# A decoder layer on one core: first weight units loaded in column parts, and the squares of two later norms added on GpSimd

## The chip, the cores and the metric

The kernel runs on one core of a Trainium2 chip. The metric is the device time of the whole program in microseconds, the median of the runs shown. Five engines have queues of their own and meet only at semaphores: TensorE (PE, the matmuls), VectorE (DVE), ScalarE (ACT), GpSimd (POOL) and SyncE (SP), which here only starts transfers. "PEld" is TensorE's weight load.

## The reference

One layer of a decoder for 512 prompt tokens and 32 sample tokens (T = 544 columns), width 1024, all in float32. Three blocks add to x: a SwiGLU block, a mixer (a gated linear memory and an attention over a paged cache) and a second SwiGLU block. Before each stands an RMSNorm over the 1024 rows:

```python
def rmsnorm(x, g):
    y = x * lax.rsqrt(jnp.mean(x * x, axis=-1, keepdims=True) + EPS)
    return y * g

f1 = swiglu(rmsnorm(x, norm_ffn1_pre), w_ffn1_gu, w_ffn1_down)
x = x + 0.5 * rmsnorm(f1, norm_ffn1_post)
mix, state = mixer(rmsnorm(x, norm_mix_pre), ...)      # starts with h @ w_in
x = x + rmsnorm(mix, norm_mix_post)
f2 = swiglu(rmsnorm(x, norm_ffn2_pre), w_ffn2_gu, w_ffn2_down)
x = x + 0.5 * rmsnorm(f2, norm_ffn2_post)
```

## The kernel before

x lies transposed, as 8 tiles of 128 rows by 544 columns (`x[:, k, :]`). A weight unit is 128 output columns of a weight matrix: 8 tiles of 128x128, one for each tile of x, 512 KB. Every product of a gate/up or input unit is made three times, because float32 is split in two parts that TensorE takes at its fast rate: ACT casts to the high part (`whi`, `xhi`), DVE subtracts it from the raw value for the low part (`wlo`, `xlo`), and PE adds high by high, high by low and low by high. With two halves of 272 columns that makes 6 matmuls for one tile of one unit.

The stages run in the order gu1, dn1, in, out, gu2, dn2. Three of them begin with a norm of x: f1pre before gu1, mpre before in, f2pre before gu2. The norm's factor is applied after the product, so PE can begin as soon as the first tile of x is split. `first_three` (line 932) is that beginning: three weight units are multiplied together, step by step with the tiles of x as they come; `x_split` counts the steps that DVE has finished. f1pre has 8 steps of a whole tile (544 columns). mpre and f2pre have 12 (`PARTS`): the first half (272 columns) of tiles 0 to 3, the second half of tiles 0 to 3, then tiles 4 to 7 whole. In both, x is updated on the way, and `norm_in` makes one step s out of this:

- DVE: `tmp` = y * `rpost` (line 2477), x = x + `tmp` (2462); ACT: `xhi` (1711), then the square `sq` (1716); DVE: `xlo` (2486), then the square is added to `accq` (2494 and 2497).
- DVE's order is tmp of s, `xlo` of s - 1, x of s, add of s - 1. ACT's is `xhi` of s, `sq` of s.
- `sq` has two buffers: ACT waits with the square of step s until that of s - 2 is added (`sq_added`). Steps 5 and 7 (`SUMMED`) are added by PE itself (line 907).
- At the end PE multiplies `accq` by ones (`sum_squares`, 897), which gives the sum over the rows.

In mpre and f2pre, PE adds behind its very first step the other half of the norm just ended (`sum_half`, 914), which waits for two DVE adds (`add_half`, 2451).

In gu1 the raw weight units land in `raw` (two slots), and unit 1 goes through slot 1, unit 2 through slot 0 again. Until the first product is ready, PE multiplies `ones` by itself 24 times (1173). SP issues all transfers of the start. GpSimd clears `rows` when dn1's last unit is used (3475 and 3476), starts the page transfers of the attention, and later makes small copies (3495) and head norms (3524, 3527). It does nothing in f2pre.

Of the kernel before, what the change touches and what calls it, by code (L numbers as in the profile page):

```python
# [18 lines left out]
ACT = mybir.ActivationFunctionType  # L19
# [140 lines left out]
def layer(nc, xT, w_gu1, w_dn1, w_in, w_out, w_gu2, w_dn2, w_pair, w_uv, vecs_d, consts_d, c0, m0_d, pages_d,  # L160
# [5 lines left out]
    with ExitStack() as ctx:  # L166
# [66 lines left out]
        H_AT = cursor[0]  # L233
        hid = put("h", [P, KF, T])
# [6 lines left out]
        w4lo = [at("w4_lo0", [P, KD // 2 * P], RT_AT, F32R), put("w4_lo1", [P, KD // 2 * P], F32R)]  # L241

# [143 lines left out]
        vecs_landed, x_landed, c_landed = sem("vecs_landed"), [sem(f"x_landed{i}") for i in range(4)], sem("c_landed")  # L386
# [237 lines left out]
        def _(sp):  # L624
# [239 lines left out]
        def _(pe):  # L864
# [72 lines left out]
            def first_three(name, norm):  # L937
# [43 lines left out]
                third = 5 if norm == "f1pre" else 2  # L981
                for s in range(2, third):
                    ready(s)
                    step(0, s)
                    step(1, s)
# [3 lines left out]
                for s in range(third):  # L989
# [3 lines left out]
                for s in range(third, n + 3):  # L993
# [178 lines left out]
            for _ in range(24):  # L1172
# [475 lines left out]
        def _(act):  # L1648
# [49 lines left out]

            def norm_in(norm, gain, second_half=None):

                name = dict(f1pre="gu1", mpre="in", f2pre="gu2")[norm]
                for s, (k, cols) in enumerate(STEPS[norm]):
# [4 lines left out]
                    if norm == "f1pre":  # L1707
                        act.wait_ge(x_landed[k // 2], 16)
                    else:
                        act.wait_ge(x_new, X_NEW[norm] + s + 1)  # L1710
# [9 lines left out]
                    if s == (4 if norm == "f1pre" else 1):  # L1720
                        hi_of_first(name, 2)
# [268 lines left out]

            nc.scalar.preload_act_table_set(LOG_EXP)
            act.wait_ge(setup, 1)
            hi_of_first("gu1", 0)
            hi_of_first("gu1", 1)
            act.wait_ge(vecs_landed, 16)
            norm_in("f1pre", V_F1PRE)
# [394 lines left out]
        def _(dve):  # L2391
# [62 lines left out]
            def norm_in(norm, gain, fresh=None):  # L2454

                name = dict(f1pre="gu1", mpre="in", f2pre="gu2")[norm]
# [9 lines left out]
                for s in range(len(steps) + 1):  # L2466
                    new = s < len(steps) and fresh is not None
# [14 lines left out]
                    if s:  # L2482
                        k, cols = steps[s - 1]
                        n = SQ_ADDED[norm] + s - 1
# [6 lines left out]
                        if s - 1 not in SUMMED[norm]:  # L2491
                            dve.wait_ge(sq_written, SQ[norm] + s)
                            if k == 0:
                                ins = nc.vector.tensor_copy(accq[:, cols], sq[:, n % 2, cols])
                            else:
# [3 lines left out]
                    if fresh is None:  # L2499
                        if s == 5:  # L2500
# [1142 lines left out]
```

## Time and profile before

| | |
|---|---|
| time before, median of 3 runs | 1311.47 us (1311.44 to 1312.65) |
| the profiled execution's own time | 1312.67 us |
| its span, first to last instruction | 1311.0 us |
| PE busy | 1287.2 us, 98% |
| DVE busy | 966.7 us, 74% |
| ACT busy | 608.1 us, 46% |
| POOL busy | 115.4 us, 9% |
| mean granted TensorE clock | 0.997 |

1.67 us of the profiled execution lie outside its span. An engine's busy share is a mean over stages that have different limits; a busy PE is not a PE at its peak rate, since neighbouring matmuls overlap. The rows below come from the page, the waits, the chain of waits, the timeline and tables of stretches.

### The profile page before, as it was taken

To read this page: it belongs to the slowest core of one execution; us is meant where nothing else is said; L and a number is where in the kernel's file an instruction comes from. 1 tells how busy PE (TensorE), PEld (TensorE's weight loads), DVE (VectorE), ACT (ScalarE), POOL (GpSimd) and SP (SyncE) were. 2 spreads that over 40 slices of the span, in tenths; PEclk is the share of its full clock that TensorE was granted. 3 is DMA by queue.
4 is the path that set the end of the run, shared out by engine and by line. 5 is a ranking of instruction groups with operands and counts; after the bars stand their busy time and mean duration, and the time that the engine had idled before them with its cause. 6 is when DMAs were issued, how large, how long until landed. Compare 5 with 4: busy or idle time off the path is not lost.

```text
span 1311.0 us, 30461 instructions
## 1 busy us (share of the span) xinstructions
PE 1287.2 (98%) x11605; PEld 1242.4 (95%) x11605; DVE 966.7 (74%) x1858; ACT 608.1 (46%) x1154; POOL 115.4 (9%) x223
## 2 busy tenths in 40 slices
PE   9999999999999999999999999999999999999997
PEld 8999999999999989898999888989899999999996
DVE  5999999885588684655555666574899999988556
ACT  5445555653356254444445223334644555465323
POOL 0000000000002103443450000000000000000000
PEclk9999999999999999999999999999999999999999
DMA  4333323232245737877886322415232233332322
GB/s 157 106 107 109 107 98 124 96 98 95 75 186 185 228 109 220 245 231 237 240 250 234 126 87 107 163 42 213 100 130 97 101 106 114 109 106 97 95 83 103
DMA packets 93402, 180.85 MB, mean 138 GB/s; under 512 B 12681, under 2 KB 55690, under 8 KB 91210
## 3 DMA queue, kind: packets, MB, share of 16 engines
q1 hardware_dynamic: 73434, 157.79, 35.7%
q0 software_dynamic: 6144, 12.60, 3.4%
q10 hardware_dynamic: 13680, 8.53, 2.2%
q8 instruction: 93, 1.52, 0.5%
q14 instruction: 51, 0.42, 0.1%
HBM read 162.29 MB, written 16.57 MB: 136 GB/s over the span
## 4 chain that ended last, share of the span: by engine, by line
PE 85%; DVE 9%; ACT 2%; issue 2%; DMA 1%; ACTq 0%; SPq 0%; DVEq 0%
PE acc L1126 21%; PE acc L1212 17%; PE acc L1048 12%; PE acc L885 7%; PE bank_a L1126 6%; PE acc L1072 4%; PE acc L957 2%; PE bank_a L1313 2%; PE acc L1327 1%; PE bank_a L1282 1%; PE acc L1381 1%; PE acc L1349 1%; DMA w_raw<-in_w_gu 1%; PE acc L1103 1%; PE acc L1353 1%
## 5 line engine op out<-in xcount | busy, mean ns | idle before, releaser
L1126 PE MATMUL acc<-x_forms,pair_w 128*128 128x272 f32 x1728 | 273.1, 288 | 0.0
L1126 PEld LDWEIGHTS acc<-x_forms,pair_w 128*128 128x128 f32 x1728 | 244.3, 188 | 0.0
L1212 PE MATMUL acc<-x_hi,w_hi 128*128 128x272 f32 x656 | 197.7, 301 | 0.2 <-DVE gt L2883 0.2
L1212 PE MATMUL acc<-x_hi,w_lo 128*128 128x272 f32 x656 | 190.6, 291 | 0.0
L1212 PE MATMUL acc<-x_lo,w_hi 128*128 128x272 f32 x656 | 190.0, 290 | 0.0
L2408 DVE TENSOR_TENSOR w_lo<-w_raw,w_hi 128x1024 fp32r<-128x1024 f32 (+1 forms) x92 | 108.2, 1176 | 107.3 <-ACT w_hi L1661 107.0
L1661 ACT ACTIVATE w_hi<-w_raw 128x1024 fp32r<-128x1024 f32 (+1 forms) x92 | 93.0, 1018 | 106.5 <-PE acc L1212 36.9
L1212 PEld LDWEIGHTS acc<-x_hi,w_hi 128*128 128x128 f32 x656 | 123.6, 188 | 4.2 <-issue 2.4
L1212 PEld LDWEIGHTS acc<-x_lo,w_hi 128*128 128x128 f32 x656 | 123.7, 189 | 1.8 <-issue 0.7
L1212 PEld LDWEIGHTS acc<-x_hi,w_lo 128*128 128x128 f32 x656 | 123.4, 188 | 1.2 <-issue 0.7
L519 POOL DMA_DIRECT2D pg<-in_lat x192 | 103.1, 537 | 207.3 <-PE acc L1381 104.4
L1126 PE MATMUL acc<-x_r,pair_w 128*128 128x272 f32 x384 | 110.6, 288 | 0.0
L2515 DVE TENSOR_TENSOR pair_w<-w_pair,pair_w 128x512 fp32r<-128x512 f32 x128 | 88.3, 690 | 22.9 <-ACT pair_w L1766 19.6
L1048 PE MATMUL acc<-h_hi,w_hi 128*128 128x272 f32 x448 | 97.2, 288 | 0.4 <-DVE w_lo L2408 0.4
L1048 PE MATMUL acc<-h_hi,w_lo 128*128 128x272 f32 x448 | 96.8, 288 | 0.0
L1048 PE MATMUL acc<-h_lo,w_hi 128*128 128x272 f32 x448 | 96.7, 287 | 0.0
L1766 ACT ACTIVATE pair_w<-w_pair 128x512 fp32r<-128x512 f32 x128 | 80.2, 628 | 33.8 <-PE acc L1126 23.3
L1766 ACT ACTIVATE pair_w<-pair_s 128x512 fp32r<-128x512 f32 x96 | 60.3, 632 | 72.6 <-DVE pair_s L2546 32.5
L1126 PE MATMUL bank_a<-x_forms,pair_w 128*128 128x272 f32 x576 | 80.4, 289 | 0.0
L1126 PEld LDWEIGHTS bank_a<-x_forms,pair_w 128*128 128x128 f32 x576 | 75.5, 188 | 0.0
L1048 PEld LDWEIGHTS acc<-h_hi,w_hi 128*128 128x128 f32 x448 | 71.6, 188 | 0.8 <-issue 0.8
L1126 PEld LDWEIGHTS acc<-x_r,pair_w 128*128 128x128 f32 x384 | 72.3, 188 | 0.0
(466 smaller groups left out, 2882.0 us busy)
## 6 DMA issues: line engine op xcount, KB each, us to landing
w_pair<-in_w_gu SPq DMA_DIRECT2D x68, 512.0 KB, 4.3
w_raw<-in_w_in SPq DMA_DIRECT2D x44, 512.0 KB, 4.6
pg<-in_key_t SPq DMA_DIRECT2D x228, 96.0 KB, 2.8
w_raw<-in_w_dn SPq DMA_DIRECT2D x32, 448.0 KB, 3.3
pg<-in_lat POOLq DMA_DIRECT2D x192, 64.0 KB, 2.9
w_raw<-in_w_gu SPq DMA_DIRECT2D x20, 512.0 KB, 3.4
block_raw<-in_w_dn SPq DMA_DIRECT2D x32, 256.0 KB, 3.7
g_mid<-gt SPq DMA_DIRECT2D x17, 272.0 KB, 3.4
```

The costliest lines, as they stand in the source:

```text
L519: eng.dma_start(pg[c % 2][:, q, j, PAGE + ROPE:PGW], one(lat, page_of(eng, c, q, j)))\
L885: ins = nc.tensor.matmul(acc[pair][:, a, 0:HT], w[:, slot, n * P:(n + 1) * P], v[:, k, a * HT:(a + 1) * HT], start=first and n == 0 and te ...
L957: ins = nc.tensor.matmul(acc[pair_of[j]][:, a, 0:HT], w, v[:, k, HALF[a]], start=k == 0 and term == 0, stop=k == KD - 1 and term == 2)
L1048: ins = nc.tensor.matmul(acc[u // 2 % 2][:, a, 0:HT], w[:, u % 2, n * P:(n + 1) * P], v[:, k, HALF[a]], start=start and n == 0 and term == ...
L1072: ins = nc.tensor.matmul(bank_of[n], w[:, k * P:(k + 1) * P], v[:, k, :], start=start and k == 0 and term == 0, stop=k == KD // 2 - 1 and ...
L1126: ins = nc.tensor.matmul(bank, w[:, k * P:(k + 1) * P], v[:, k, :], start=start and k == 0 and term == 0, stop=k == KD // 2 - 1 and term == 2,
L1212: ins = nc.tensor.matmul(acc[0][:, a, 0:HT], w[:, i % 2, k * P:(k + 1) * P], v[:, k, a * HT:(a + 1) * HT], start=k == 0 and term == 0, sto ...
L1313: ins = nc.tensor.matmul(b[:, 0:n], w[:, q], v[:, 0:n], start=term == 0, stop=term == 4)
L1661: nc.scalar.activation(whi[:, slot, 0:tiles * P], raw[:, slot, 0:tiles * P], ACT.Copy)\
L1766: nc.scalar.activation(pair_weight_hi(s, n), pair_form(s, n), ACT.Copy).then_inc(pair_hi, 1)
L2408: nc.vector.tensor_tensor(wlo[:, slot, 0:tiles * P], raw[:, slot, 0:tiles * P], f32(whi[:, slot, 0:tiles * P]), ALU.subtract).then_inc(w_s ...
L2515: nc.vector.tensor_tensor(lo, pair_form(s, n), f32(hi), ALU.subtract).then_inc(pair_split, 1)
```

## The change

The start (f1pre and gu1's first three units). The units no longer pass through `raw`: they land in `head_w`, which lies where `h` will be. Each comes in four parts of 256 columns (128 KB), part j with the weight tiles for tiles 2j and 2j + 1 of x, and the parts stand in SP's queue between the pairs of x tiles. Tiles 0 and 1 of x are issued by ACT, one by one. ACT and DVE split the parts in the same order (`head`), and PE takes all three units in each step from the beginning, where it took unit 2 only after step 4. PE's multiplications of `ones` are 14 instead of 24.

The later stages. In mpre and f2pre DVE makes no more adds of the squares of x; GpSimd makes the ten of each (`add_squares`): in mpre behind the clearing of `rows`, in f2pre at the end of its program.

```diff
+        head_w = at("head_w", [P, 3, KD * P], H_AT)
...
-                    weight_units(name, 0, 1)
-                    sp.dma_start(vecs[:], vecs_d).then_inc(vecs_landed, 16)
-                    sp.dma_start(raw[:, 1, 0:KD * P], w_gu1[1]).then_inc(w_landed[1], 16)
-                    for j in range(4):
+                    weight_part(0, 0).then_inc(w_landed[0], 16)
+                    sp.dma_start(vecs[:], vecs_d).then_inc(vecs_x0_landed, 16)
+                    weight_part(1, 0).then_inc(w_landed[1], 16)
+                    weight_part(2, 0).then_inc(x_landed[0], 16)
+                    for j in range(1, 4):
+                        weight_part(0, j).then_inc(x_landed[j], 16)
                         sp.dma_start(x[:, 2 * j:2 * j + 2, :], xT[:, 2 * j:2 * j + 2, :]).then_inc(x_landed[j], 16)
-                        if j == 1:
-                            weight_units(name, 2, 1)
-                    sp.wait_ge(w_split, 2)
+                        weight_part(1, j).then_inc(x_landed[j], 16)
+                        if j < 3:
+                            weight_part(2, j).then_inc(x_landed[j], 16)
+                    sp.wait_ge(w_hi, 2)
+                    weight_part(2, 3).then_inc(w_landed[0], 16)
                     sp.dma_start(raw[:, 1, 0:KD * P], w_gu1[3]).then_inc(w_landed[1], 16)
+                    sp.wait_ge(xhi_done, KD - 1)
...
-            for _ in range(24):
+            for _ in range(14):
                 nc.tensor.matmul(acc[1][:, 0, 0:P], ones[:], ones[:], start=True, stop=True)
...
+            act.dma_start(x[:, 0, :], xT[:, 0, :]).then_inc(vecs_x0_landed, 16)
+            act.dma_start(x[:, 1, :], xT[:, 1, :]).then_inc(x_landed[0], 16)
             nc.scalar.preload_act_table_set(LOG_EXP)
...
-                        if s - 1 not in SUMMED[norm]:
-                            dve.wait_ge(sq_written, SQ[norm] + s)
-                            if k == 0:
-                                ins = nc.vector.tensor_copy(accq[:, cols], sq[:, n % 2, cols])
-                            else:
-                                dve.wait_ge(sq_added, n)
-                                ins = nc.vector.tensor_tensor(accq[:, cols], accq[:, cols], sq[:, n % 2, cols], ALU.add)
-                            ins.then_inc(sq_added, 1)
...
+            def add_squares(norm):
+
+                for s, (k, cols) in enumerate(STEPS[norm]):
+                    if s in SUMMED[norm]:
+                        continue
+                    n = SQ_ADDED[norm] + s
+                    if s in (0, 4):
+                        pool.wait_ge(a_read, A.taken(f"{POST[norm]}{s // 4}"))
+                    pool.wait_ge(sq_written, SQ[norm] + s + 1)
+                    if k == 0:
+                        ins = nc.gpsimd.tensor_copy(accq[:, cols], sq[:, n % 2, cols])
+                    else:
+                        pool.wait_ge(sq_added, n)
+                        ins = nc.gpsimd.tensor_tensor(accq[:, cols], accq[:, cols], sq[:, n % 2, cols], ALU.add)
+                    ins.then_inc(sq_added, 1)
...
             pool.wait_ge(w_used, IN_U)
             nc.gpsimd.memset(rows[:], 0.0).then_inc(rows_clear, 1)
+            add_squares("mpre")
```

DVE at the start of the program, before: two whole units are split before the first tile of x.

```order
L2421 TENSOR_TENSOR w_lo<-w_raw,w_hi 128x1024
L2417 TENSOR_TENSOR w_lo_91<-w_raw,w_hi 128x512
L2417 TENSOR_TENSOR w_lo_92<-w_raw,w_hi 128x512
L2486 SCALAR_TENSOR_TENSOR x_lo<-x,vecs,x_hi 128x544
L2494 COPY accq<-sq 128x544
```

DVE at the same place in the changed kernel.

```order
L2504 TENSOR_TENSOR w_lo<-head_w,w_hi 128x256
L2508 SCALAR_TENSOR_TENSOR x_lo<-x,vecs,x_hi 128x544
L2504 TENSOR_TENSOR w_lo_92<-head_w,w_hi 128x256
L2508 SCALAR_TENSOR_TENSOR x_lo<-x,vecs,x_hi 128x544
L2504 TENSOR_TENSOR w_lo<-head_w,w_hi 128x256
L2515 COPY accq<-sq 128x544
```

The first tile of x is split behind 256 columns of one unit, where 2048 columns of two units stood before it.

POOL at the beginning of mpre, from the clearing of `rows` (row one, there before too) to its first page transfer (last row), in the changed kernel; what stands between is new.

```order
L3562 MEMSET rows 128x544
L3555 COPY accq<-sq 128x272
L3558 ISA
L3558 TENSOR_TENSOR accq<-accq,sq 128x272 x3
L3555 COPY accq<-sq 128x272
L3558 TENSOR_TENSOR accq<-accq,sq 128x272
L3558 TENSOR_TENSOR accq<-accq,sq 128x544 x4
L510 TENSOR_LOAD ptab
```

```order
L3495 COPY wide<-qk 128x128 x3
L3524 ISA
L3524 TENSOR_SCALAR ssr<-ssr 128x5
L3527 TENSOR_TENSOR ssr<-ssr 128x5
```

The adds now stand in front of the first page transfer, and the one reload has moved from the mixer's first head to between the first copy and the first add of mpre.

## Rows read from the trace of the kernel before

**Rows 1.** The page, part 1: busy us, share of the span, instructions of each engine.
```profile
PE 1287.2 (98%) x11605; PEld 1242.4 (95%) x11605; DVE 966.7 (74%) x1858; ACT 608.1 (46%) x1154; POOL 115.4 (9%) x223
```

**Rows 2.** PE's waits: who waited for whom, us in total, times, longest.
```profile
PE acc L957 <- DVE x_lo L2486: 3.2, 4, 2.0
...
PE acc L957 <- DVE w_lo L2421: 0.7, 1, 0.7
```

**Rows 3.** Chain of waits, 0 to 40 us: start, length, what.
```profile
1.80 5.67 DMA w_raw<-in_w_gu
...
10.72 18.26 PE acc L957 x132
...
31.40 8.72 PE acc L885 x70
```

**Rows 4.** Timeline of the start: start, length, instruction, [idle before <- releaser].
```profile
1.15 7.61 PE L1173 MATMUL acc<-ones 128*128 128x128 f32 x48 [1.15 <-POOL ones L3473]
1.33 0.42 SPq L691 DMA_DIRECT2D vecs<-in_vecs  x1
...
4.53 0.17 DVE L2844 TENSOR_SCALAR vhalf<-vecs 128x8 f32<-128x8 f32 x1 [4.53 <-DMA vecs<-in_vecs]
...
8.91 0.75 ACT L1711 ACTIVATE x_hi<-x,vecs 128x544 fp32r<-128x544 f32 x1 [0.36 <-DMA x<-in_xT]
...
9.79 0.78 DVE L2486 SCALAR_TENSOR_TENSOR x_lo<-x,vecs,x_hi 128x544 fp32r<-128x544 f32 x1
...
10.72 0.49 PE L957 MATMUL acc<-x_hi,w_hi 128*128 128x272 f32 x2 [1.96 <-DVE x_lo L2486]
```

**Rows 5.** Stretches: engines' busy us (x), granted clock, DMA share, GB/s.
```profile
0.00:8.00 8.00, 6.85 (x43) 6.85 (x44) 1.47 (x3) 2.85 (x3) 0.42 (x6) 1.00 0.72 244
...
12.00:14.00 2.00, 2.00 (x12) 2.00 (x10) 2.00 (x4) 2.00 (x5) 0.00 (x0) 0.54 0.86 346
14.00:16.00 2.00, 2.00 (x12) 2.00 (x12) 2.00 (x4) 2.00 (x4) 0.00 (x0) 0.60 0.08 29
```

**Rows 6.** Timeline of mpre, DVE: a half step, then a whole one.
```profile
384.36 0.43 DVE L2462 TENSOR_TENSOR x<-x,tmp 128x272 f32<-128x272 f32 x1
...
385.83 0.43 DVE L2462 TENSOR_TENSOR x<-x,tmp 128x272 f32<-128x272 f32 x1
...
392.71 0.72 DVE L2462 TENSOR_TENSOR x<-x,tmp 128x544 f32<-128x544 f32 x1
393.35 0.72 DVE L2497 TENSOR_TENSOR accq<-accq,sq 128x544 f32<-128x544 f32 x1
393.98 0.72 DVE L2477 TENSOR_TENSOR tmp<-y_ffn,rpost 128x544 f32<-128x544 f32 x1
394.62 0.78 DVE L2486 SCALAR_TENSOR_TENSOR x_lo<-x,vecs,x_hi 128x544 fp32r<-128x544 f32 x1
395.31 0.72 DVE L2462 TENSOR_TENSOR x<-x,tmp 128x544 f32<-128x544 f32 x1
```

**Rows 7.** POOL's groups by shape: line, op, count, busy us, mean ns, idle before.
```profile
L3495 POOL COPY wide<-qk 128x128 f32<-128x128 f32 x6 | 1.6, 289 | 0.0
...
L3476 POOL MEMSET rows<- 128x544 f32 x1 | 0.6, 552 | 379.6 <-PE acc L1048 379.6
L3473 POOL MEMSET ones<- 128x128 f32 x1 | 0.2, 204 | 0.0
```

**Rows 8.** Timeline of DVE and POOL at 784 us.
```profile
783.89 1.22 DVE L2408 TENSOR_TENSOR w_lo<-w_raw,w_hi 128x1024 fp32r<-128x1024 f32 x1
784.04 1.22 POOL L3495 COPY wide<-gt 128x128 f32<-128x128 f32 x1 [11.38 <-DVE gt L2883]
```

**Rows 9.** Timeline of mpre's beginning: POOL and PE.
```profile
380.74 0.55 POOL L3476 MEMSET rows<- 128x544 f32 x1 [379.64 <-PE acc L1048]
...
381.78 0.73 PE L914 MATMUL bank_a<-accq,ones 128*128 128x272 f32 x2 [0.72 <-DVE accq L2451]
```

**Rows 10.** Timeline of POOL, before its first head norm.
```profile
731.96 0.20 POOL L3524 TENSOR_SCALAR ssr<-ssr 128x5 f32<-128x5 f32 x1 [24.41 <-ACT rt L2314]
```

More of the change, by code:

```diff
@@ L385, in layer @@
         v_ready, v_read = sem("v_ready"), sem("v_read")
-        vecs_landed, x_landed, c_landed = sem("vecs_landed"), [sem(f"x_landed{i}") for i in range(4)], sem("c_landed")
+        vecs_x0_landed, x_landed, c_landed = sem("vecs_x0_landed"), [sem(f"x_landed{i}") for i in range(4)], sem("c_landed")
         setup = sem("setup")
@@ L980, in first_three @@
                 step(1, 1)
[L981 to L985, printed above, removed]
                 if name == "gu2":
@@ L988, in first_three @@
                 pe.wait_ge(w_split, U + 3)
-                for s in range(third):
+                for s in range(2):
                     step(2, s)
@@ L992, in first_three @@
                         sum_half(POST[norm], 1)
-                for s in range(third, n + 3):
+                for s in range(2, n + 3):
                     ready(s)
@@ L1719, in norm_in @@
                         inverse_half(POST[norm], rpost, D, 1)
-                    if s == (4 if norm == "f1pre" else 1):
+                    if s == 1:
                         hi_of_first(name, 2)
@@ L1989, in down @@
                 square_half(norm, KD - 2, 1)
+            act.dma_start(x[:, 0, :], xT[:, 0, :]).then_inc(vecs_x0_landed, 16)
+            act.dma_start(x[:, 1, :], xT[:, 1, :]).then_inc(x_landed[0], 16)
             nc.scalar.preload_act_table_set(LOG_EXP)
             act.wait_ge(setup, 1)
[L1993 to L1996, printed above, removed]
+            head()
             gate_up("gu1", "f1pre")
@@ L2452, in add_half, with head, weight_low, x_low @@
                     .then_inc(half_added, 1)
-            def norm_in(norm, gain, fresh=None):
-                name = dict(f1pre="gu1", mpre="in", f2pre="gu2")[norm]
+            def head():
+                def weight_low(u, j):
+                    hi, lo = head_halves(u, j)
+                    return nc.vector.tensor_tensor(lo, head_part(u, j), f32(hi), ALU.subtract)
+                def x_low(k):
+                    dve.wait_ge(xhi_done, k + 1)
+                    nc.vector.scalar_tensor_tensor(out=xlo[:, k, :], in0=x[:, k, :],
+                                                   scalar=vecs[:, V_F1PRE + k:V_F1PRE + k + 1], in1=f32(xhi[:, k, :]),
+                                                   op0=ALU.mult, op1=ALU.subtract).then_inc(x_split, 1)
+                def add_square(k):
+                    dve.wait_ge(sq_written, k + 1)
+                    if k == 0:
+                        ins = nc.vector.tensor_copy(accq[:], sq[:, 0, :])
+                    else:
+                        dve.wait_ge(sq_added, k)
+                        ins = nc.vector.tensor_tensor(accq[:], accq[:], sq[:, k % 2, :], ALU.add)
+                    ins.then_inc(sq_added, 1)
+                dve.wait_ge(w_hi, 1)
+                weight_low(0, 0).then_inc(w_split, 1)
+                x_low(0)
+                dve.wait_ge(w_hi, 2)
+                weight_low(1, 0).then_inc(w_split, 1)
+                x_low(1)
+                dve.wait_ge(w_hi, 3)
+                weight_low(2, 0).then_inc(w_split, 1)
+                add_square(0)
+                add_square(1)
+                for j in range(1, 4):
+                    dve.wait_ge(xhi_done, 2 * j + 1)
+                    for u in range(3):
+                        weight_low(u, j)
+                    for k in (2 * j, 2 * j + 1):
+                        x_low(k)
+                        add_square(k)
+            def norm_in(norm, gain, fresh):
+                name = dict(mpre="in", f2pre="gu2")[norm]
                 steps = STEPS[norm]
@@ L2466, in norm_in @@
                 for s in range(len(steps) + 1):
-                    new = s < len(steps) and fresh is not None
+                    new = s < len(steps)
                     if new:
@@ L3530, in _ @@
                     widen_values(h + 1, 0)
+            add_squares("f2pre")
 def constants():
```

62 lines of the change are left out of this document (48 added, 14 removed).

## The prediction, made before the changed kernel ran

> **What bounds the kernel now.** I read the busy times first, then PE's waits, the chain of waits and the timeline of three places: the start, the norm mpre and the norm f2pre. PE is busy for 98% of the span, DVE for 74% [rows 1]. PE works nearly all the time, so a microsecond is to be had only where PE waits for others or where its clock is low, and one is lost wherever PE is made to wait anew. PE's waits name two places that the change touches: products of `first_three` wait for `xlo` of DVE, 3.2 us in four waits, the longest 2.0 [rows 2], and `sum_half` of mpre waits 0.72 us [rows 9].
>
> At the start, PE's first product runs at 10.72 us, behind 1.96 us of idleness [rows 4]; what ends last there is a weight transfer, then a cast, two subtractions of weights and `xlo` [rows 3]. Soon after, the granted clock is 0.54 and 0.60 from 12 to 16 us [rows 5], which is the lower level, 1.2 GHz, for most of that time. The stage's three units are done at 31.40 [rows 3].
>
> In mpre's whole steps DVE is saturated: from one update of x to the next is 395.31 - 392.71 = 2.60 us, with four starts packed between them, `accq` 0.63, `tmp` 0.64, `xlo` 0.69 and x 0.64 [rows 6]. PE needs for such a step 18 matmuls. Its rate is 132 matmuls in 18.26 us [rows 3], from which the low clock has to be taken out. At half rate for some 3 us it costs half of that, and I take 1.6: 16.66 us, 0.126 each, 2.25 us for 18. Half steps come every 385.83 - 384.36 = 1.47 us [rows 6] for 9 matmuls, 1.13 us.
>
> **The start, part by part.** *First product.* It now needs 256 columns of unit 0, `vecs` and tile 0. `vecs` is issued at 1.33 and seen at 4.53, behind 512 KB [rows 4]; now 128 KB stand ahead of it. I take 4.4. Then the cast of tile 0 (0.75), `xlo` (0.78) and 0.15 of hand-over, as from 10.57 to 10.72 [rows 4]: 6.05 us, against 10.72: -4.7. The 14 multiplications of `ones` end at 1.15 + 7.61 x 14/24 = 5.6 [rows 4], so they aren't in the way. *Second group.* Tiles 2 and 3 need the bytes of both groups, 2 x (3 x 131 + 557) KB = 1.9 MB. The core had moved 8.00 x 244 = 1.95 MB by 8.0 us [rows 5]; smaller rows may be slower, so 8.0 at best. Then three casts of 256 columns, by size 256/544 of 0.75 = 0.35 each, the cast of tile 2, three subtractions of 0.37 (by size from 0.78) and `xlo`, with overlaps of some 0.1 between neighbours: 8.0 + 1.0 + 0.75 + 1.0 + 0.75 = 11.5. PE has done its first 36 matmuls at 6.05 + 4.5 = 10.55. It waits 0.95 us. From then on a group costs PE 4.5 us and DVE 3 x 0.3 + 4 x 0.66 = 3.6, so PE isn't starved again. *Clock.* The low clock cost about 1.6 us and came after 1.96 us of idleness. The two new gaps are 0.45 and 0.95 us; I assume no fall, -1.6. Sum: -4.7 + 0.95 - 1.6 = **-5.35 us**, between -3.75 (the clock falls all the same) and -6.3 (no second gap). SP's 15 issues of some 0.45 us each end near 8 us, ahead of every use; ACT's two issues push its table load back to about 3 us, before the first part lands.
>
> **The later stages: what goes.** Ten DVE instructions in each: four whole adds of 0.63 [rows 6], four half ones and two copies. In the whole steps the next limit is x of s (0.72), cast of s on ACT (0.75), `xlo` (0.78, of which 0.70 count): 2.2 us, and PE's own 2.25. So three intervals of 2.60 would become 2.25, -1.05. Half steps are held by that same chain through ACT, 1.44 of 1.47, and gain nothing. In f2pre a wait of 0.67 us for unit 1's low part, [rows 2], last line, goes almost wholly, since two of the ten stood before what it waits for: -0.55.
>
> **What comes: the price of an add on POOL.** The trace has no such add. POOL writes 128x128 in 0.204 and 128x544 in 0.552 us, 0.84 ns per element and 0.10 fixed; a copy of 128x128 takes 0.289 [rows 7], so reading adds 0.66 ns per element. A whole add costs 0.10 + 0.46 = 0.56 us if both reads run under the write, and 0.56 + 2 x 0.36 = 1.28 if nothing does; a half one 0.33 to 0.69. I take 1.2 and 0.65, since the copy, the nearest row, shows that reading isn't hidden.
>
> **What comes: the port.** A POOL copy that takes 0.29 took 1.22 beside a DVE subtraction with two SBUF inputs, and ended 0.15 after it (785.26 and 785.11) [rows 8]. So it was held until DVE was through. All DVE work of the norm stages has two SBUF inputs. No row shows the reverse, a DVE instruction held by POOL; I expect it, for a port that one of them owns keeps the other out. But the blocked copy began to stream some 0.14 us before DVE's end, so what is exclusive is shorter than the instruction, at both. With that, a whole step is some 2.8 us instead of 2.6 (three DVE streams of 0.6 and POOL's 1.05), a half step 1.63 instead of 1.47. Three whole and four half steps: 3 x 0.2 + 4 x 0.16 = 1.25. The last add ends later and `sum_squares` waits for it: +0.6. Per stage +1.85.
>
> The Trainium skill, page "SBUF — State Buffer", section "SBUF: two separate sides", says more: the shared pair is an exclusive lock for the whole instruction, also against a DVE operation with two SBUF inputs. The blocked copy agrees for one direction. By that rule alone the stages would cost what the third case below has. The page "GPSIMD Engine Reference", section 3.1, has 4497 ns for an add of 2048 elements; an estimate from it is 1.2 us for 544, within my bounds.
>
> **What comes: a late first add.** POOL's first add of mpre stands behind the clearing of `rows`, which ends at 381.29 [rows 9]; before, DVE had added the first squares by 379.9. ACT's square of step 2 waits for that first copy, and behind it in ACT's queue stands the square that `sum_half` needs. `sum_half` comes at about 383.0 instead of 381.78, and PE stands before it: +1.2.
>
> Sums: f2pre +1.85 - 0.55 = +1.3; mpre +1.85 + 1.2 - 0.15 (a little of `sum_half`'s old wait) = +2.9. The later stages lose **+4.2 us**.
>
> **The library reload.** In POOL's order one reload stands between the first copy and the first add of mpre. Before, it ran somewhere in 24.4 us of idleness ahead of the head norm [rows 10], so the trace bounds it by 0 and 24.4. Up to some 2.5 us it hides: only the square of step 3 waits for the add behind it. I take it as hidden, since no wait is seen anywhere for one. The page "GPSIMD Engine Reference", section 2.1, has about 6 us for the first call to a newly loaded library; an estimate with it is 3 us on PE's path, the fourth case.
>
> **Forecast.** -5.35 + 4.2 = -1.15 us on the profiled execution's 1312.67; that lies 1.20 above the median, 1311.47, which I take as the base: 1310.3 us.
>
> **Rivals.** *Second case, no interference in the direction POOL to DVE.* For it: POOL's clearing of `rows` ran its 0.55 us [rows 9] with DVE at work. Against it: the blocked copy. Then f2pre gains 1.05 + 0.55 = 1.6, mpre 1.05 less the late first add of 1.2, together -1.4, and the whole -6.75: 1304.7. *Third case, whole-instruction exclusion, slower.* Its place is x of step s: POOL's 1.2 us fits nowhere beside DVE, so a whole step is 1.24 + 0.64 + 0.70 + 0.72 = 3.30 (+0.70, three times) and a half step 0.65 + 0.36 + 0.41 + 0.44 = 1.86 (+0.40, four times), with two copies at +0.2 and the last add at +0.9: +5.0 per stage, less 0.55 to 0.9 as before. +4.1 in f2pre, +4.8 in mpre, together +8.9 and in all +3.55: 1315.0. It decides against the start's gain once an exclusive whole add is longer than about 0.8 us. *Fourth case, the reload on the path.* +3.0 on the first case: +1.85, 1313.3; every microsecond above 2.5 that it takes costs one. *That the start's change does nothing* (the first product waits for the last byte as before) I hold for improbable, since only 128 KB and one tile stand ahead of it.
>
> **How the numbers follow.** Chances: first case 0.32, second 0.27, third 0.24, fourth 0.17. 0.2% of the time, 2.6 us, is about what a measurement of this kernel can tell from no change; the bounds are 1308.9 and 1314.1. Faster: the second case and 0.07 of the first (a start at -6.3, a shorter add): 0.34. Same: 0.24 of the first and 0.08 of the fourth: 0.32. Slower: the third, 0.09 of the fourth and 0.01 of the first: 0.34. The cases lie close in chance, so the range has to hold nearly all of them: 1304.0 (the second with a start at -6.1) to 1316.6 (the third with a start at -3.75). Outside are a reload together with the third case and a start at -6.3 with no interference.
>
> **What would show it.** The start: PE's first product near 6.0, a second wait near 10.5, a granted clock of 1.00 through 16 us, the three units done near 26.0. The stages: POOL's adds beside DVE's rows. In the second case DVE's 0.72 stay 0.72 and whole steps come every 2.25 us; in the first and third DVE's instructions grow beyond 1 us where an add runs, or POOL's adds do, and steps come every 2.8 or 3.3. The reload shows as the gap between POOL's first copy and first add in mpre: under 2.5 us it is hidden. I am wrong if the clock falls again at the start, or if DVE isn't delayed by POOL at all.

## The result, and the profile after

| | before | after |
|---|---|---|
| median, both measured together | 1312.65 us (5 runs, 1311.44 to 1313.25) | 1318.41 us (5 runs, 1318.11 to 1319.56) |
| the profiled execution's own time | 1312.67 us | 1319.56 us |
| its span | 1311.0 us | 1317.9 us |

The ratio is 1.0053, with a 95% interval of 1.0041 to 1.0064: the change makes the kernel slower by 0.5%. (The two medians alone give 1.0044; the executions of before stand in two groups 1.7 us apart, as shown under before_ones32, so its median of five leans to one of them.) The time of 1318.41 us lies outside the predicted range (1304.0 to 1316.6) and 8.1 us above the forecast of 1310.3.

The busy times of after, which answer to [rows 1]:

```profile
PE 1286.3 (98%) x11585; PEld 1241.0 (94%) x11585; DVE 971.3 (74%) x1846; ACT 609.5 (46%) x1163; POOL 136.6 (10%) x243
```

DVE has 12 instructions less and is busy 4.6 us longer. So something stretches its instructions. PE's waits of after (who waited for whom, us in total, times, longest) answer to [rows 2]:

```profile
PE acc L977 <- DVE x_lo L2570: 7.2, 10, 0.9
PE bank_a L934 <- DVE accq L2497: 2.1, 2, 1.9
...
PE acc L977 <- ACT y_mix L1936: 1.5, 1, 1.5
...
PE acc L977 <- DVE x_lo L2508: 0.8, 1, 0.8
```

L2508 is `xlo` of the start, L2570 that of the two later norms. The 3.2 us of [rows 2] are those of all three norms: the start's one wait of 1.96 us shrank to 0.79, and the 1.2 us of mpre and f2pre grew to 7.2.

**The start.** Timeline of after (start, length, instruction, idle before it), which answers to [rows 4]:

```profile
1.15 6.24 PE L1188 MATMUL acc<-ones 128*128 128x128 f32 x28 [1.15 <-POOL ones L3543]
...
4.21 0.42 ACT L1717 ACTIVATE w_hi<-head_w 128x256 fp32r<-128x256 f32 x1 [1.11 <-DMA head_w<-in_w_gu]
...
4.74 0.75 ACT L1720 ACTIVATE x_hi<-x,vecs 128x544 fp32r<-128x544 f32 x1
...
5.53 0.79 DVE L2508 SCALAR_TENSOR_TENSOR x_lo<-x,vecs,x_hi 128x544 fp32r<-128x544 f32 x1 [0.37 <-ACT x_hi L1720]
...
7.15 0.49 PE L977 MATMUL acc<-x_hi,w_hi 128*128 128x272 f32 x2
...
9.13 1.03 ACT L1717 ACTIVATE w_hi<-head_w 128x256 fp32r<-128x256 f32 x3 [0.28 <-DMA head_w<-in_w_gu]
...
12.68 0.52 PE L977 MATMUL acc<-x_hi,w_hi 128*128 128x272 f32 x2 [0.79 <-DVE x_lo L2508]
```

The first product comes at 7.15 us instead of 10.72, the second group of parts is seen at 9.13, and PE waits once more, up to 12.68. The stage's next products, behind the three units, begin at 27.21 us instead of 31.24, where the prediction's sign was near 26.0. The granted clock (third figure from the right) stays 1.00, where it was 0.54 and 0.60 in [rows 5]:

```profile
12.00:14.00 2.00, 1.32 (x10) 1.32 (x11) 2.00 (x4) 2.00 (x5) 0.00 (x0) 1.00 1.06 399
14.00:16.00 2.00, 2.00 (x18) 2.00 (x17) 2.00 (x5) 2.00 (x5) 0.00 (x0) 1.00 0.37 139
```

**A whole step of mpre.** Timeline of after, ACT, DVE and POOL together, which answers to [rows 6]:

```profile
393.70 0.79 DVE L2570 SCALAR_TENSOR_TENSOR x_lo<-x,vecs,x_hi 128x544 fp32r<-128x544 f32 x1
394.29 1.41 POOL L3558 TENSOR_TENSOR accq<-accq,sq 128x544 f32<-128x544 f32 x1 [1.99 <-ACT sq L1763]
394.40 1.88 DVE L2547 TENSOR_TENSOR x<-x,tmp 128x544 f32<-128x544 f32 x1
396.32 0.75 ACT L1758 ACTIVATE x_hi<-x,vecs 128x544 fp32r<-128x544 f32 x1 [2.11 <-DVE x L2547]
...
397.81 1.88 DVE L2547 TENSOR_TENSOR x<-x,tmp 128x544 f32<-128x544 f32 x1
```

GpSimd's add begins at 394.29, 0.11 us ahead of DVE's update of x. The add ends at 395.70, and x at 396.28, which is 0.58 later; alone it takes 0.72 [rows 6]. So DVE's instruction can have done almost nothing before the add was over. ACT's cast keeps its length (0.75). The updates of x come every 397.81 - 394.40 = 3.41 us instead of 2.60.

### The profile page after: what moved, and what is told of

Same layout as the page of the kernel before. It is cut to its first block, busy times and chain, and to the rows that moved or that the text cites. A ratio compares the mean times of both kernels' runs of the same rounds, so it can differ in the third digit from the quotient of the medians.

```text
span 1317.9 us, 30453 instructions
## 1 busy us (share of the span) xinstructions
PE 1286.3 (98%) x11585; PEld 1241.0 (94%) x11585; DVE 971.3 (74%) x1846; ACT 609.5 (46%) x1163; POOL 136.6 (10%) x243
## 3 DMA queue, kind: packets, MB, share of 16 engines
q8 instruction: 93, 1.52, 0.5%
## 4 chain that ended last, share of the span: by engine, by line
PE 58%; issue 30%; DVE 8%; ACT 2%; DMA 1%; ACTq 0%; POOL 0%; DVEq 0%; SPq 0%; POOLq 0%
PE acc L1227 17%; PE acc L1141 10%; PE acc L1063 6%; PE acc L905 4%; PE bank_a L1141 3%; PE acc L1087 2%; PE bank_a L1328 2%; PE acc L1342 1%; DVE x L2547 1%; PE bank_a L1297 1%; PE acc L1396 1%; PE acc L1364 1%; DMA w_raw<-in_w_gu 1%; PE acc L1118 1%; PE acc L1368 1%
```

## The experiments

All times are medians. The two columns on the right are the ratio to the kernel before, measured in the same session, and its 95% interval. Times of different sessions are subtracted below. The kernel before has two groups of times (see before_ones32), and the lower one lay at 1311.1 to 1311.3 us on average in each of the four sessions of these runs, so such differences hold to some tenths of a microsecond.

| kernel | us | ratio | interval |
|---|---|---|---|
| after | 1318.41 | 1.0053 | 1.0041 to 1.0064 |
| start_only | 1309.47 | 0.9979 | 0.9970 to 0.9988 |
| pool_f2pre | 1313.14 | 1.0009 | 1.0000 to 1.0018 |
| tiny_adds | 1308.30 | 0.9971 | 0.9961 to 0.9981 |
| memset_adds | 1307.98 | 0.9969 | 0.9956 to 0.9981 |
| start_parts | 1308.52 | 0.9975 | 0.9965 to 0.9985 |
| start_ones10 | 1308.86 | 0.9976 | 0.9966 to 0.9986 |
| rows_late | 1317.73 | 1.0044 | 1.0030 to 1.0058 |
| copy_adds | 1311.61 | 0.9997 | 0.9988 to 1.0006 |
| pool_half | 1313.14 | 1.0007 | 0.9998 to 1.0016 |
| one_input | 1314.89 | 1.0023 | 1.0014 to 1.0032 |
| split_adds | 1316.47 | 1.0035 | 1.0023 to 1.0047 |
| before_ones32 | 1311.18 | 0.9991 | 0.9981 to 1.0000 |

### Which half of the change costs what

**start_only**: DVE makes all adds of squares again (in `norm_in`, as before the change).

```diff
+                        if True and s - 1 not in SUMMED[norm]:
...
+                                ins = nc.vector.tensor_tensor(accq[:, cols], accq[:, cols], sq[:, n % 2, cols], ALU.add)
-            add_squares("mpre")
...
-            add_squares("f2pre")
```

> The changed kernel with DVE making all adds of squares again; only the new start is left. Theory (A, port): the start gains what its own steps show, 4.0 us, and the whole later loss comes from GpSimd's adds, so the time is 1312.65 - 4.0 = 1308.6 us, with mpre's whole steps back at 2.60 us. Rival (C, something of the new start is paid back later, in transfers or clock): above 1311.

It took 1309.47 us, 0.9 above the expectation and 8.9 us less than after. So the start gains 3.2 us by the medians, and GpSimd's adds lose 8.9. Its groups of DVE's update of x by shape (count, busy us, mean ns, idle before) are

```profile
L2547 DVE TENSOR_TENSOR x<-x,tmp 128x272 f32<-128x272 f32 x16 | 7.0, 436 | 0.1
L2547 DVE TENSOR_TENSOR x<-x,tmp 128x544 f32<-128x544 f32 x8 | 5.7, 717 | 0.0
```

and the same groups of after, with GpSimd's adds,

```profile
L2547 DVE TENSOR_TENSOR x<-x,tmp 128x544 f32<-128x544 f32 x8 | 12.7, 1586 | 0.0
L2547 DVE TENSOR_TENSOR x<-x,tmp 128x272 f32<-128x272 f32 x16 | 9.3, 579 | 0.1
...
L3558 POOL TENSOR_TENSOR accq<-accq,sq 128x544 f32<-128x544 f32 x8 | 11.3, 1409 | 18.5 <-ACT sq L1763 18.5
L3558 POOL TENSOR_TENSOR accq<-accq,sq 128x272 f32<-128x272 f32 x8 | 6.8, 855 | 11.7 <-ACT sq L1763 8.8 <-PE bank_a L927 2.6
```

The whole updates of x alone grew by 7.0 us. A whole add takes 1.41 us on GpSimd. A half one takes 0.76 where nothing blocks it; the mean of 0.855 holds blocked ones.

**pool_f2pre**: start_only, with GpSimd making the adds of f2pre alone.

```diff
+                        if norm == "mpre" and s - 1 not in SUMMED[norm]:
...
-            add_squares("mpre")
```

> As start_only, but GpSimd makes the ten adds of f2pre alone. Theory A: f2pre costs 5.0 us by PE's waits, so 1308.6 + 5.0 = 1313.6 us, and mpre with its late first add and its low clock the other 5 to 6 us. If mpre's late first add alone were the cause of the loss, this run would be near 1309.

1313.14 us: f2pre costs 3.7 us over start_only, where 5.0 were expected, and mpre the remaining 5.3. The time itself came within 0.5 us of the expected 1313.6 only because the start's gain had been put 0.9 us too high.

**pool_half**: GpSimd makes only the half-step adds and copies of both stages, DVE the four whole ones.

```diff
+                        if cols not in HALF and s - 1 not in SUMMED[norm]:
...
-                    if s in SUMMED[norm]:
+                    if s in SUMMED[norm] or cols not in HALF:
```

> The changed kernel with GpSimd making only the six half-step adds and copies of each stage and DVE the four whole ones. Rule E (the port serves one instruction at a time, and a step takes the longer of the chain through ACT, 2.24 us whole and some 1.44 half, and the sum of all port times, 1.98 of DVE plus GpSimd's add): a half step has 3 x 0.37 of DVE plus 0.76 = 1.87 us only where an add meets it, whole steps are back at 2.60; cost some 1 us for each stage over start_only and mpre's late copy 1.2: 1309.5 + 3.2 = 1312.7 us. Third case of the prediction, taken by steps (0.40 for each of four half steps): the same +1.6 for each stage less what DVE saves, 1313 us. If the loss sits in the whole steps alone: 1310 us.

1313.14 us, near both accounts that shared the loss between half and whole steps (1312.7 and 1313, which it can't tell apart), and 3 us above the one that put it in the whole steps alone. The half steps of both stages cost 3.7 us together, mpre's late first copy among them, and the whole ones 8.9 - 3.7 = 5.2. In its timeline a half add meets x thus:

```profile
386.40 0.77 POOL L3567 TENSOR_TENSOR accq<-accq,sq 128x272 f32<-128x272 f32 x1 [2.13 <-ACT sq L1763]
386.45 1.02 DVE L2547 TENSOR_TENSOR x<-x,tmp 128x272 f32<-128x272 f32 x1
```

### Is it the length of GpSimd's work, its signals, or what it reads?

**tiny_adds**: every add of GpSimd replaced by a memset of one column, same waits and signals.

```diff
-                        ins = nc.gpsimd.tensor_tensor(accq[:, cols], accq[:, cols], sq[:, n % 2, cols], ALU.add)
+                        ins = nc.gpsimd.memset(accq[:, cols.start:cols.start + 1], 1.0)
```

> The changed kernel with each of GpSimd's adds replaced by a memset of one column of the same tile: same waits, same signals, DVE relieved, almost no work on GpSimd. The sum of squares is left out. Theory A: DVE's x stays at 0.72 us, whole steps come every 2.3 us; f2pre gains 1.6, mpre gains 1.0 but keeps its late first copy and the low clock behind it (+2.5): 1308.6 - 1.6 + 1.5 = 1308.5 us. If semaphores by way of GpSimd were what costs (rival D), it would stay above 1315.

1308.30 us, 1.2 us less than start_only, with all waits by way of GpSimd in place. The semaphores by that way aren't what costs.

**memset_adds**: every add replaced by two memsets of the whole tile, one behind the other.

```diff
-                        ins = nc.gpsimd.tensor_tensor(accq[:, cols], accq[:, cols], sq[:, n % 2, cols], ALU.add)
+                        nc.gpsimd.memset(accq[:, cols], 1.0).then_inc(pchain, 1)
+                        own2[0] += 1
+                        pool.wait_ge(pchain, own2[0])
+                        ins = nc.gpsimd.memset(accq[:, cols], 1.0)
```

> The changed kernel with each of GpSimd's adds replaced by two memsets of the same tile, one behind the other: 1.1 us for a whole step and 0.7 for a half one, beside 1.4 and 0.8 of the adds, nothing read. The sum of squares is left out. Theory A (adds and DVE's instructions exclude each other because both read two operands from SBUF): DVE's x stays at 0.72 us and whole steps come every 2.3 to 2.6 us, 1308.5 to 1310 us. Rival B (the length of GpSimd's work by itself holds the steps up, whatever it reads): steps of about 3.1 us, 1315 us or more.

1307.98 us. Timeline of its whole steps in mpre:

```profile
391.56 0.56 POOL L3559 MEMSET accq<- 128x544 f32 x1 [1.08 <-ACT sq L1764]
...
391.69 0.72 DVE L2548 TENSOR_TENSOR x<-x,tmp 128x544 f32<-128x544 f32 x1
...
392.17 0.55 POOL L3562 MEMSET accq<- 128x544 f32 x1
...
393.93 0.72 DVE L2548 TENSOR_TENSOR x<-x,tmp 128x544 f32<-128x544 f32 x1
```

GpSimd is busy 1.1 us beside x, and x still takes 0.72. Whole steps come every 2.24 us, which is the 2.25 that the prediction gave for a DVE relieved and undisturbed. So it isn't the length of GpSimd's work. The memset writes SBUF and reads nothing.

**copy_adds**: every add replaced by a copy, one operand read.

```diff
-                        ins = nc.gpsimd.tensor_tensor(accq[:, cols], accq[:, cols], sq[:, n % 2, cols], ALU.add)
+                        ins = nc.gpsimd.tensor_copy(accq[:, cols], sq[:, n % 2, cols])
```

> The changed kernel with GpSimd's adds replaced by copies of the square into accq: one operand read instead of two. The sum of squares is left out. If only two-operand instructions of GpSimd exclude DVE's, DVE's x stays at 0.72 us and whole steps come every 2.25 us, 1308.0 us as with the memsets. If any read does it, x grows by the length of the copy (about 0.75 us for 544 columns, by 0.41 for 272), whole steps come every 2.7 to 2.9 us and the time is 1311 to 1314 us.

1311.61 us, in the range of "any read does it".

```profile
389.65 0.71 POOL L3558 COPY accq<-sq 128x544 f32<-128x544 f32 x1 [3.49 <-ACT sq L1763]
389.77 1.16 DVE L2547 TENSOR_TENSOR x<-x,tmp 128x544 f32<-128x544 f32 x1
...
392.45 1.16 DVE L2547 TENSOR_TENSOR x<-x,tmp 128x544 f32<-128x544 f32 x1
```

The copy ends at 390.36 and x at 390.93, again 0.57 behind. The steps come every 2.68 us.

**one_input**: the add stays, but DVE's update of x reads one operand.

```diff
-                    nc.vector.tensor_tensor(x[:, k, cols], x[:, k, cols], tmp[:, cols], ALU.add).then_inc(x_new, 1)
+                    nc.vector.tensor_scalar(x[:, k, cols], x[:, k, cols], 1.0, None, ALU.mult).then_inc(x_new, 1)
```

> The changed kernel with x = x + tmp of DVE in mpre and f2pre replaced by x = x * 1, which reads one operand from SBUF instead of two. The update of x by the block's output is left out. If GpSimd's add holds back only DVE instructions with two SBUF operands, x takes no longer than alone (0.4 to 0.7 us) where an add runs, though tmp or x_lo may be held instead: steps of 2.4 to 2.9 us, 1309 to 1313 us. If it holds back any DVE instruction that reads SBUF, x grows to about 1.6 us, the add's 1.41 plus its own stream, and steps come every 3.1 us or more, 1316 us.

```profile
388.15 0.43 DVE L2547 TENSOR_SCALAR x<-x 128x544 f32<-128x544 f32 x1
...
393.12 1.41 POOL L3558 TENSOR_TENSOR accq<-accq,sq 128x544 f32<-128x544 f32 x1 [1.71 <-ACT sq L1763]
393.23 1.60 DVE L2547 TENSOR_SCALAR x<-x 128x544 f32<-128x544 f32 x1
```

The one-operand instruction takes 0.43 us alone and 1.60 beside the add, so it is held as well; the expected 1.6 us was met. Steps came every 3.12 us, and the time, 1314.89, was 1 us under the 1316 given. One thing stays open: this instruction is also a faster one. It saves 0.29 us of 0.72, from 0.64 to about 0.35 us for the same 544 columns if both have the same end of 0.08, so it runs at nearly twice the rate of the two-operand one. Whether a one-operand instruction at the slower rate is held too, no run shows.

These whole steps fit one rule: a step takes the longer of the chain x, cast, `xlo` (2.24 us) and the sum of what DVE and GpSimd need of something that only one of them can have. DVE's need, from start to start in [rows 6], is 0.64 + 0.69 + 0.64 = 1.97 without the add.

| GpSimd's part | sum | measured step |
|---|---|---|
| two memsets, 1.1 us, nothing read | 1.97 | 2.24 (the chain) |
| copy, 0.71 | 2.68 | 2.68 |
| add, 1.41, x with one operand (some 0.3 less) | 3.1 | 3.12 |
| add, 1.41 | 3.38 | 3.41 |
| none, DVE adds, 0.63 | 2.60 | 2.60 |

**split_adds**: each whole add as two of 272 columns.

```diff
+                        if cols not in HALF:
+                            nc.gpsimd.tensor_tensor(accq[:, HALF[0]], accq[:, HALF[0]], sq[:, n % 2, HALF[0]], ALU.add)
+                        part = cols if cols in HALF else HALF[1]
-                        ins = nc.gpsimd.tensor_tensor(accq[:, cols], accq[:, cols], sq[:, n % 2, cols], ALU.add)
+                        ins = nc.gpsimd.tensor_tensor(accq[:, part], accq[:, part], sq[:, n % 2, part], ALU.add)
```

> The changed kernel with each whole add of GpSimd made as two adds of 272 columns, 0.76 us each. Rule E (the sum of port times sets a whole step): 1.98 + 1.52 = 3.5 us a step instead of 3.40, 1318.4 + 0.6 = 1319 us; DVE's x grows by only 0.65, and tmp is held by the second half. Rival (only the chain x, cast, x_lo counts, and tmp has room for the second half): steps of 2.8 us, 3 to 4 us faster, 1315 us.

```profile
395.15 1.12 POOL L3559 TENSOR_TENSOR accq<-accq,sq 128x272 f32<-128x272 f32 x1 [0.78 <-ACT sq L1763]
395.57 1.28 DVE L2547 TENSOR_TENSOR x<-x,tmp 128x544 f32<-128x544 f32 x1
396.24 1.26 POOL L3561 TENSOR_TENSOR accq<-accq,sq 128x272 f32<-128x272 f32 x1
...
396.96 1.11 DVE L2562 TENSOR_TENSOR tmp<-y_ffn,rpost 128x544 f32<-128x544 f32 x1
...
398.70 1.29 DVE L2547 TENSOR_TENSOR x<-x,tmp 128x544 f32<-128x544 f32 x1
```

1316.47 us: both expectations missed it, one by 2.5 and one by 1.5 us. A step takes 3.13 us, not 3.5 and not 2.8. DVE and GpSimd now block each other in turn: the first half add is 1.12 instead of 0.76, since it waits for `xlo`; x waits for it; the second half waits for x; `tmp` waits for the second half. Each half takes (3.13 - 1.97)/2 = 0.58 us out of DVE's time, less than the 0.76 that it lasts. So a part of an instruction doesn't count when the two engines alternate, the begin of one under the end of the other. That part is real, but it doesn't appear where a whole add stands against x.

### The late first copy of mpre

**rows_late**: the clearing of `rows` moved behind the adds.

```diff
+            add_squares("mpre")
             pool.wait_ge(w_used, IN_U)
             nc.gpsimd.memset(rows[:], 0.0).then_inc(rows_clear, 1)
-            add_squares("mpre")
```

> The changed kernel with GpSimd's clearing of rows moved behind its adds of mpre, so that the first copy doesn't stand behind it. Theory (the late first copy costs 1.2 us, as the prediction had it): PE's wait before sum_half falls from 1.87 to some 0.7 us, 1318.4 - 1.2 = 1317.2 us. If the library reload then comes into the open it would cost some of that again: 1318 or more.

1317.73 us, 0.7 less than after; the intervals of the two ratios overlap, so the size isn't shown. The traces show where the rest went. Timeline of after, L934 being `sum_half`:

```profile
377.23 0.41 POOL L3555 COPY accq<-sq 128x272 f32<-128x272 f32 x1
...
377.68 0.43 ACT L1763 ACTIVATE sq<-x 128x272 f32<-128x272 f32 x1 [1.64 <-POOL accq L3555]
...
377.79 1.69 POOL L3558 TENSOR_TENSOR accq<-accq,sq 128x272 f32<-128x272 f32 x2
...
378.92 1.03 PE L934 MATMUL bank_a<-accq,ones 128*128 128x272 f32 x2 [1.87 <-DVE accq L2497]
```

and rows_late:

```profile
375.06 1.01 DVE L2547 TENSOR_TENSOR x<-x,tmp 128x272 f32<-128x272 f32 x1
...
377.02 1.15 POOL L3558 TENSOR_TENSOR accq<-accq,sq 128x272 f32<-128x272 f32 x1 [1.25 <-ACT sq L1763]
...
377.47 0.99 DVE L2497 TENSOR_TENSOR accq<-accq,sq 128x272 f32<-128x272 f32 x1
378.52 0.73 PE L934 MATMUL bank_a<-accq,ones 128*128 128x272 f32 x2 [1.52 <-DVE accq L2497]
```

With the copy early, the adds meet DVE's work ahead of `sum_half`: x takes 1.01 and the half sum 0.99 instead of 0.43. The wait falls only from 1.87 to 1.52 us, where 0.7 was expected. One cost took the place of the other.

### The start

**start_parts**: start_only, with DVE waiting for ACT's three casts of weights instead of the cast of x behind them (the semaphore `rows_clear` is borrowed for it; its later waits are raised by 3).

```diff
                     for u in range(3):
-                        weight_high(u, j)
+                        ins = weight_high(u, j)
+                    ins.then_inc(rows_clear, 1)
...
-                    dve.wait_ge(xhi_done, 2 * j + 1)
+                    dve.wait_ge(rows_clear, j)
```

> start_only with one wait changed: for groups 1 to 3 of the weight parts DVE waits for ACT's three casts instead of the cast of x that stands behind them, so that its three subtractions run beside ACT's cast. In start_only DVE stood idle some 1.1 us there and PE's second wait was 1.6 us. Theory (the second wait comes from this order): PE's second wait falls by about 0.8 us and the time to 1309.47 - 0.8 = 1308.7 us. Rival (only the late landing of the second group counts): the wait stays, 1309.5 us.

1308.52 us, as expected by the absolute time. The ratio (0.9975) can't be told from that of start_only (0.9979), so the gain isn't shown by the times. The traces show it. From the moment the second group is seen to PE's next product, start_only takes 13.54 - 9.98 = 3.56 us and start_parts 11.97 - 9.06 = 2.91, so the new order is worth 0.65 us. In the chain of waits of start_only (start, length, what) the stage's three units are done at

```profile
28.22 11.83 PE acc L905 x95
```

against 31.40 [rows 3], a gain of 3.18, and in that of start_parts at

```profile
26.66 13.45 PE acc L905 x108
```

Of these further 1.56 us, 0.92 come from the second group, which was seen that much earlier in this execution.

**start_ones10**: start_parts with 10 multiplications of ones instead of 14.

```diff
-            for _ in range(14):
+            for _ in range(10):
```

> start_parts with 10 instead of 14 multiplications of ones. Theory (the ones run at half pace in the new start and end only at 7.2, after the first low part is ready at 6.33): the first product comes at 6.4, 0.7 us earlier, but PE then waits that much longer for the second group, so nothing is gained, 1308.7 us within 0.3. Rival: with fewer ones the clock is still low when the products begin, first product at 6.4 and 1 us or more lost, 1309.7 us or more.

1308.86 us, as the theory had it. The first product came at 6.49 instead of 7.12, and PE stood again before the second group:

```profile
6.49 0.48 PE L977 MATMUL acc<-x_hi,w_hi 128*128 128x272 f32 x2 [0.71 <-DVE x_lo L2509]
11.87 0.51 PE L977 MATMUL acc<-x_hi,w_hi 128*128 128x272 f32 x2 [0.64 <-DVE x_lo L2509]
```

The second group's landing limits the new start, not the first product.

**before_ones32**: the kernel before with 32 multiplications of ones.

```diff
-            for _ in range(24):
+            for _ in range(32):
```

> The kernel before with 32 instead of 24 multiplications of ones, which reach to about 10.5 us, so that PE isn't idle ahead of its first product at 10.72. Theory (the prediction's clock term): the granted clock stays 1.00 from 12 to 16 us and the time falls by 1.5 us, to 1310.5 us beside 1312.0 of before. Rival: the low clock has nothing to do with the 1.96 us of idleness, or the executions of before mostly don't have it: within 0.5 us of before. The new start was worth 3.2 us where the prediction had 5.35, and 1.6 of these were this term.

1311.18 us, beside a median of 1312.95 for before in that session; the ratio is 0.9991. The expectation was 1310.5. In the profiled execution the ones reach to 10.02, the first product comes a microsecond later than before (a weight unit was seen at 8.48 instead of 7.49), and 1.68 us of idleness stand before it. So the 32 multiplications did not take the idleness away, as they were meant to, and the run can't show what the idleness does. Yet the clock doesn't fall (stretches of PE alone: busy us, granted clock, DMA share, GB/s):

```profile
12.00:14.00 2.00, 2.00 (x18) 1.00 0.98 373
14.00:16.00 2.00, 2.00 (x18) 1.00 0.41 159
```

What the times show is more than a median. The 91 executions of the kernel before in all sessions stand in two groups, 41 around 1311.3 us and 50 around 1312.9; only 5 of them lie between 1311.85 and 1312.35. All 11 of before_ones32 lie between 1310.67 and 1312.08, and are centred on the lower group. The profiled execution of before, 1312.67 us with the low clock of [rows 5], belongs to the upper one. The groups differ in the clock: of the 86 executions whose mean granted clock is recorded, 34 of the 39 in the lower group have 0.998, and 46 of the 47 in the upper one have 0.996 or 0.997. A thousandth of the span is 1.3 us. So the upper group is the one with the clock lower somewhere, by about the right amount for 1.7 us. That the place is the start, as in the one profile, fits but isn't shown: no profile of a lower one is at hand.

## Why the prediction was wrong

The forecast missed by 8.1 us. Of this 4.7 are the later stages (8.9 instead of 4.2), 2.2 the start (-3.2 instead of -5.35), and 1.2 the base (1312.65 instead of 1311.47).

**"So what is exclusive is shorter than the instruction, at both"** is the step that failed. It was taken from the 0.14 us by which a blocked copy began under DVE's end [rows 8], and it turned into 0.2 us a whole step. The exclusion holds for practically the whole instruction, and in the direction POOL to DVE that no row had shown: x ends 0.58 us behind the add. A whole step costs 0.81 us more, not 0.2. The prediction's 2.85 us for a step was 3 x 0.6 of DVE and 1.05 of POOL; the measured 3.41 is 1.97 of DVE and the whole 1.41 of POOL. Of the difference, about 0.21 is the price of the add, 0.15 what was taken off it as not exclusive, and 0.17 the same at DVE's three. The rule of the Trainium skill (page "SBUF — State Buffer", section "SBUF: two separate sides"), that the pair of ports is locked for the whole instruction, and against an operation with two SBUF inputs only by a GpSimd one that reads SBUF, agrees with these traces for DVE's update of x with its two inputs: 1.88 us beside an add, 1.16 beside a copy, 0.72 beside memsets. Not all of a duration counts, though: x ends 0.14 us sooner after the add than it takes alone, and in split_adds each half add costs 0.58 of its 0.76.

**The price of an add** was 1.41 us instead of 1.2, and 0.76 instead of 0.65, both above the bounds of 1.28 and 0.69. The estimate gave each operand 0.36 us over the write's 0.55. The runs show that the first costs 0.16 (a copy of 544 columns takes 0.71) and the second another 0.70: two operands aren't twice one. The other estimate of 1.2 us, by proportion from 2048 elements, was as much too low.

**The third case had the mechanism, and its total by luck.** It put whole steps at 3.30 us (3.41 measured), and its point of decision, a whole add over some 0.8 us, was passed. It also put the later stages at +8.9, which is what was measured, but that sum doesn't follow from its terms. With +5.0 for a stage, the late first add's 1.2 and the 0.15 of `sum_half`, mpre comes to 6.05, not 4.8; with f2pre at 4.1 to 4.45 the two lose 10.2 to 10.5. Measured were 5.3 in mpre and 3.7 in f2pre. Inside it two sizes were off: the whole steps, priced at 0.70 each for three in a stage, cost 0.81 for each interval, and the last add +0.36 instead of +0.9 (from the last `xlo` to `sum_squares` 402.56 - 400.50 = 2.06 us after, 1.70 in start_only).

**f2pre: the wait of 0.67 us** was to go, -0.55. It became 1.5 us in after (PE on `y_mix` L1936, in the waits above) and 0.9 in pool_f2pre. The two adds that stood before the low part went, but GpSimd's own adds at the same place held DVE's `tmp` to 0.65 us and x to 1.01 instead of 0.43. What was removed from a queue came back through the shared resource: in tiny_adds, with the same order and no adds, the wait is 0.41.

**mpre's late first add** was right: `sum_half` starts 378.92 - 376.51 = 2.41 us behind the first product, 1.26 before, +1.15 against +1.2. In tiny_adds it is 2.40, so it comes from the order alone.

**The library reload** was right: GpSimd's first copy ends at 377.64, and its first add begins at 377.79. At most 0.15 us; the fourth case falls. The prediction's estimate of 3 us, from a first call of about 6 (with 2.5 of it hidden it would have been 3.5), has no counterpart in this trace.

**mpre's clock** was not foreseen. Behind the 1.87 us of idleness before `sum_half` the granted clock goes to its lower level, 1.2 GHz (stretches of PE alone, after):

```profile
378.00:380.00 2.00, 1.08 (x4) 0.80 0.97 360
380.00:382.00 2.00, 2.00 (x10) 0.50 0.94 386
```

At the lower level 10 matmuls stand in 2 us where 18 would run: 8 x 0.125 = 1.0 us, and some 0.7 more between 379.2 and 380 and up to 382.6, where it ends. The profiled execution lies 1.15 us above the median of its kernel. The clock stays 1.00 at the same place in tiny_adds, memset_adds, split_adds and copy_adds, with waits of 1.86 to 2.02 us, and falls in one_input. So it belongs to single executions; that it is no part of the 8.9 of the medians is likely and not shown.

**The start.** *First product*, 6.05 predicted, 7.15 measured, 6.49 to 7.15 over the kernels with the new start. Two things were missed. The cast of the first weight part (0.42) stands in ACT's queue ahead of tile 0, so that `xlo` ends at 6.32. And the ones keep PE until 7.15, not 5.6: they were priced by proportion, 14/24 of 7.61, but the first of them run slower than the later ones: 28 passes took 6.24 us in after, and in before 32 took 5.66 and the next 16 only 1.95. *Second group*: bytes were to be there at 8.0 and were seen at 9.13, and as late as 10.41 in tiny_adds. The `xlo` behind it was 0.65 us late further because DVE waited for the cast of x ahead of its subtractions (start_parts). The wait's size, 0.95 predicted and 0.79 measured in after, came out right by luck, since the first product was late too; it was 1.62 in start_only and 2.10 in tiny_adds, which have the same start. *Clock*: it didn't fall, as assumed. But the 1.6 us were read from an execution of the upper group and taken off a median, 1311.47, that lies in the lower one. "That lies 1.20 above the median" stood in the forecast as a plain offset; most likely it was the same loss, so that it was counted twice (a reading: the groups are shown, their place in the kernel isn't). Against the lower group (1311.3) the start gains 1.8 us, against the upper (1312.9) 3.5.

**Ranges.** 1316.6 was the third case with a start at -3.75. With that case's terms added up it would have been 1317.9 to 1318.2, still under 1318.41. The start's ends were also too near: both kept the first product at 6.05, and -3.75 left out only the clock term.

The version that beats both kernels is the new start alone: start_only, 0.9979 (0.9970 to 0.9988), or start_parts, 0.9975 (0.9965 to 0.9985).

## What to carry to other kernels

Moving elementwise work from DVE to GpSimd didn't relieve DVE here, where both read SBUF: GpSimd's duration counted as DVE's own. Here 0.63 us of DVE became 1.41 of the same resource. Count it so until a trace of your kernel says otherwise. The move pays only where that sum stays below the chain through the other engines, or where GpSimd only writes. When one execution is profiled, place it among the unprofiled times before a gain is read from it: a loss that only some executions have is worth its share.

## What the runs showed of the hardware beyond that

- One operand is enough on either side. A GpSimd copy of 0.71 us held a DVE add, and a GpSimd add held a DVE instruction with one operand (0.43 us alone, 1.60 beside it), one that runs at nearly twice the rate of the two-operand one; a slower one wasn't tried. Two memsets of 0.55 us held nothing.
- A held two-operand DVE instruction of 544 columns ends 0.57 to 0.58 us behind GpSimd's, behind an add and a copy alike; one of 272 columns 0.30 (from 387.17 to 387.47 in pool_half), and the one-operand one of 544 columns also 0.30 (394.53 and 394.83 in one_input). ACT's casts and squares kept 0.75 and 0.64 us beside the adds.
- GpSimd, 128 partitions, float32: add of 544 columns 1.41 us, of 272 0.76; copy 0.71 and 0.43; memset 0.55 and 0.33.
- Much the same idleness of PE is followed by a fall of the granted clock in one execution and not in the next: ahead of `sum_half` 1.87 us (fell, after and one_input), 1.86 (didn't, tiny_adds and split_adds), 2.02 (didn't, copy_adds); at the start 1.96 (fell, before), 1.68 (didn't, before_ones32).
